# Moving masks, sigmoids and squares within the output pass of a gated recurrence

**Trace summary.** One profiled execution on the slowest core, in us unless ns is written; L12 is line 12 of the kernel. 1 busy time (PEld: TensorE's weight loads), 2 busy tenths in 40 slices (PEclk: granted clock), 3 DMA queues, 4 the chain that ended last, 5 costly groups with the idle time before them and its releaser, 6 DMA issues.

```text
span 1435.8 us, 18991 instructions; the slowest of 8 cores (1422.0 to 1435.8 us)
## 1 busy us (share of the span) xinstructions
PE 1273.9 (89%) x7608; PEld 611.8 (43%) x7608; DVE 779.0 (54%) x1275; ACT 530.8 (37%) x930; POOL 264.4 (18%) x244
## 2 busy tenths in 40 slices
PE   0898999988677689899999996698999999999996
PEld 0444555443334244444444442244444444444442
DVE  2861111256667683444333334999636465474698
ACT  0444777665656653552222221244131201203100
POOL 0007250023233341024443332000000000000000
PEclk9999999999888889999999998999999999999998
DMA  9511004001010042472234205201532131130122
GB/s 201 157 65 41 14 26 61 1 15 23 8 23 8 15 89 59 67 162 33 33 41 58 35 30 140 51 30 30 89 53 36 30 59 30 30 55 5 44 88 103
DMA packets 41064, 76.75 MB, mean 53 GB/s; under 512 B 2448, under 2 KB 25360, under 8 KB 39952
## 3 DMA queue, kind: packets, MB, share of 16 engines
q0 software_dynamic: 30480, 39.85, 18.6%
q1 hardware_dynamic: 10496, 35.69, 7.4%
HBM read 106.99 MB, written 8.39 MB: 80 GB/s over the span
## 4 chain that ended last, share of the span: by engine, by line
PE 66%; DVE 19%; ACT 6%; DMA 4%; issue 4%; POOL 1%; SPq 0%; DVEq 0%; POOLq 0%; ACTq 0%
PE pp L1026 14%; PE pp L987 12%; PE pp L1037 10%; PE pp L992 6%; PE pp L810 4%; DVE big L1296 4%; PE pp L733 3%; DMA big<-x 3%; ACT big L1047 3%; DVE big L1487 3%; PE pp L702 3%; PE pp L730 2%; PE pp L706 2%; PE pp L745 2%; PE pp L807 2%
## 5 line engine op out<-in xcount | busy, mean ns | idle before, releaser
L1047 ACT ACTIVATE big<-pp 128x512 f32<-128x512 f32 (+4 forms) x610 | 387.2, 652 | 661.2 <-PE pp L1026 266.5
L1296 DVE TENSOR_TENSOR big<-pp,big 128x512 f32<-128x512 f32 (+2 forms) x496 | 321.1, 656 | 352.9 <-PE pp L992 153.1
L1026 PE MATMUL pp<-big 128*128 128x512 bf16 x1024 | 227.3, 383 | 0.0
L1037 PE MATMUL pp<-big 128*128 128x512 bf16 x1024 | 222.9, 380 | 0.0
L987 PE MATMUL pp<-big 128*128 128x512 bf16 x768 | 181.4, 379 | 1.2 <-ACT big L1047 1.2
L1037 PEld LDWEIGHTS pp<-big 128*128 128x128 bf16 x1024 | 100.4, 98 | 121.6 <-issue 1.3
L1026 PEld LDWEIGHTS pp<-big 128*128 128x128 bf16 x1024 | 100.5, 99 | 119.8 <-issue 3.3
L810 PE MATMUL pp<-big 128*128 128x512 bf16 x512 | 128.2, 401 | 7.2 <-ACT big L1047 7.2
L987 PEld LDWEIGHTS pp<-big 128*128 128x128 bf16 x768 | 75.1, 98 | 91.7 <-issue 1.3
L992 PE MATMUL pp<-big 128*128 128x512 bf16 x384 | 98.6, 379 | 0.0
L620 POOL TENSOR_TENSOR big<-big 128x512 bf16<-128x512 f32 (+1 forms) x64 | 79.0, 1255 | 58.0 <-DVE big L1391 57.9
(11 more groups left out here) (104 smaller groups left out, 1222.6 us busy)
## 6 DMA issues: line engine op xcount, KB each, us to landing
big<-x SPq DMA_DIRECT2D x32, 512.0 KB, 13.7
big<-w_ff POOLq DMA_DIRECT2D x16, 1024.0 KB, 8.3
y<-big SPq DMA_DIRECT2D x16, 512.0 KB, 2.6
big<-w_mg POOLq DMA_DIRECT2D x8, 768.0 KB, 9.3
big<-lnp SPq DMA_DIRECT2D x8, 512.0 KB, 6.4
big<-w_hgs POOLq DMA_DIRECT2D x16, 256.0 KB, 5.6
big<-nab SPq DMA_DIRECT2D x8, 448.0 KB, 3.5
big<-w_na POOLq DMA_DIRECT2D x3, 1024.0 KB, 16.8
```

Source lines behind the costliest of these rows:

```text
L1026: pe.go(e.matmul(out=bk, lhsT=w1[g % 2][:, kc, fb * 128:(fb + 1) * 128], rhs=x1T[:, kc, tb * 512:(tb + 1) * 512], start=(kc == 0), stop=(k ...
L1037: pe.go(e.matmul(out=bk, lhsT=hT[g_ % 3][:, fb, i * 128:(i + 1) * 128], rhs=w2[g_ % 3][:, fb, hf * 512:(hf + 1) * 512], start=(g_ == g and ...
L1047: act.go(e.activation(out=out, in_=in_, func=func, scale=scale), s)
L1296: dve.go(e.tensor_tensor(out=out, in0=in0, in1=in1, op=op), s)
```

**Timings so far.**

| | before |
|---|---|
| median of three runs | 1437.54 us |
| profiled execution, its own time | 1437.03 us |
| its span, slowest core | 1435.8 us |
| spans of the 8 cores | 1422.0 to 1435.8 us |
| TensorE busy | 1273.9 us (89%) |
| VectorE busy | 779.0 us (54%) |
| ScalarE busy | 530.8 us (37%) |
| chain that ended last, TensorE | 66% of the span |
| chain that ended last, VectorE | 19% |
| chain that ended last, ScalarE | 6% |

**Task.**

```python
q = silu(hq);  v = hi
f = lb + (1 - lb) * sigmoid(fpre);  k = (1 - lb) * sigmoid(-fpre);  g = log(f)   # for each direction
b = cumsum(g)                                    # within a chunk of 64
a = einsum('bhtk,bhtsk,bhsk->bhts', qt, decay, kt)          # masked to the chunk and direction
o = einsum(a, vt) + einsum(qt * exp(b), state)
state = exp(b_last) * state + einsum(kt * exp(b_last - b), vt)
o = o_fwd + o_bwd
o = o * rsqrt(mean(square(o), axis=-1) + 1e-6)
o = o * norm_g * silu(hog)
```

**Modification.** On VectorE, the two cumulative sums of the next head's forward direction no longer stand ahead of the masks, but one behind each of the first two masks; the scaled keys and the backward sums move back by one or two masks. On ScalarE, the four evictions of the next backward forget gate come directly after the SiLU of the output gate, ahead of the exponentials (hg_X). hg_norm is split in two: hg_sq takes the four squares, hg_rms the logarithm and exponential. The squares of block 0 stand ahead of the fourth sigmoid, and the rest is put in a new order. TensorE's and GpSimd's lists are untouched; no operation is added or left out.

```diff
-            def hg_norm(h, b):
+            def hg_sq(h, b):
...
                     act.go(e.activation(out=junk[:, q, :], in_=bk[:, q * 128:(q + 1) * 128], func=AF.Square,
                                         accum_out=ssq[B % 2][:, q:q + 1]), a_sq if q == 3 else None)
+
+            def hg_rms(h, b):
+
+                B = 4 * h + b
                 act.wait_ge(a_sq, B + 1)
...
                 if h < 3:
-                    hg_X(h + 1, 0, 0)
-                    hg_X(h + 1, 0, 1)
                     for n in range(4):
+                        if n == 3:
+                            hg_sq(h, 0)
                         hg_evict(HGB, h + 1, n)
-                    hg_G(h + 1, 1, 0)
-                    hg_G(h + 1, 1, 1)
-                    hg_norm(h, 0)
-                    hg_G(h + 1, 1, 2)
-                    hg_G(h + 1, 1, 3)
+                    hg_rms(h, 0)
+                    for j in range(2):
+                        hg_G(h + 1, 1, 2 * j)
+                        hg_G(h + 1, 1, 2 * j + 1)
+                        hg_X(h + 1, 0, j)
                     hg_E(h + 1, 0, 0)
+                    hg_sq(h, 1)
+                    hg_rms(h, 1)
                     hg_X(h + 1, 1, 0)
-                    hg_norm(h, 1)
+                    hg_E(h + 1, 0, 1)
                     hg_X(h + 1, 1, 1)
-                    hg_E(h + 1, 0, 1)
                     hg_E(h + 1, 1, 0)
+                    hg_sq(h, 2)
+                    hg_rms(h, 2)
                     hg_E(h + 1, 1, 1)
-                    hg_norm(h, 2)
                     hg_ktok(h + 1, 0)
...
-                if more:
-                    hg_scan(h + 1, 0, 0)
-                    hg_scan(h + 1, 0, 1)
                 for m in range(8):
                     hg_mask(h, m)
-                    if more and m in (1, 2):
-                        hg_kt(h + 1, 0, m - 1)
+                    if more and m < 2:
+                        hg_scan(h + 1, 0, m)
                     if m == 3:
                         hg_on(h, 0)
                     if more and m in (3, 4):
-                        hg_scan(h + 1, 1, m - 3)
+                        hg_kt(h + 1, 0, m - 3)
+                    if more and m in (4, 5):
+                        hg_scan(h + 1, 1, m - 4)
                     if m == 5:
                         hg_y(h, 0)
                         hg_on(h, 1)
-                    if more and m in (5, 6):
-                        hg_kt(h + 1, 1, m - 5)
+                    if more and m in (6, 7):
+                        hg_kt(h + 1, 1, m - 6)
```

More of the change, by code:

```diff
@@ L1192, in act_program @@
                 if h >= 1:
-                    hg_norm(h - 1, 3)
+                    hg_sq(h - 1, 3)
+                    hg_rms(h - 1, 3)
                 for x in hg_alpha(h):
@@ L1224, in act_program @@
                             hg_evict("mq", h, n)
-                        hg_norm(h, b)
+                        hg_sq(h, b)
+                        hg_rms(h, b)
             def mem_exp(k):
```

**Forecast.** Engines wait for one another in turn, nearly all of each pass on the chain that ended last. Gain 11.4 less 4 given back, 7.4 us, makes about 1430 us; 8 of 10 cases between 1424 and 1438.5.

**After the run.** Run time went down by 0.53%.

| | before | after |
|---|---|---|
| median | 1437.54 us (three runs, 1435.78 to 1438.41) | 1429.37 us (five runs, 1427.32 to 1429.59) |
| ratio to before | | 0.9947, 95% interval 0.9933 to 0.9962 |
| profiled execution, its own time | 1437.03 us | 1428.58 us |
| span, slowest core | 1435.8 us | 1427.5 us |

Faster by 8.2 us by these medians, or 0.5% by the ratio. A fourth run of the kernel before took 1435.46 us; with it the median before is 1436.66 us and the gain 7.3 us. Runs in which the cores of one die or of both showed a lower clock and took longer are left out of every comparison, here and in the experiments.

A forecast was written before the change was run, and what follows sets the result against it.

The forecast's parts named there:

- The early masks: Second and third head: with the first mask ahead of the sums, outputs, projections and fourth sigmoid start up to 5.7 us earlier.
- Nothing gained in the first head: First head: the sums are already done when the first masks wait for TensorE, so no gain there.
- The second half of a pass: After the fourth sigmoid: later keys, backward sums and exponentials lengthen it by 1 to 2 us in three heads, 4 us together.
- The reason that was priced: Last scaled keys stand behind the last mask; 1 to 2 us per head, from mask (0.68 us) and keys (1.23 us).
- What the prediction named without a price: Second half of a pass: the backward sums and the exponentials also come later; no separate size given.
- The dropped table load: ScalarE: SiLU straight to sigmoid saves one 1.28 us table load per pass, but in the shadow of the projections.
- The way to the other side: Keys, transposition, next table load 3 us later per pass, two more loads each, early gain halved: near 1443 us; slower, chance 0.11.

**Why the prediction was right.**

The time forecast was 1430 us, and 1429.37 us was measured. The main cause was the one argued: in the second and third head the first masks no longer wait for the next head's cumulative sums, and TensorE starts the outputs and the projections between them at once. With the sums put back ahead of the masks, and nothing else undone, the kernel took 1442 and 1446 us; with the masks moved ahead alone, in the kernel before, it took 1424.8 to 1429.0 us. That the sum came out so close is luck: two sizes were off in opposite directions.

A pass is read in two parts here. The first runs from the head's first state (a copy on VectorE that opens its chain of states) to the end of the fourth sigmoid (the last eviction of the next head's backward forget gate), the second from there to the next head's first state.

- **The early masks, put at 5.7 us in each of two heads, 11.4 in all.** Mechanism right, size too small. The first part fell from 45.83 to 38.48 us in the second head and from 45.92 to 38.47 in the third, 14.8 us in all. In each the first mask came 5.7 us earlier, as argued. The rest is TensorE's pace, which the prediction left out: idle for 5 us before the outputs, TensorE ran the next 6 us at a mean granted clock of 0.62, and one projection took 3.28 us; without the gap the clock stayed at 1.00 and the same projection took 1.89 us. From the first output to the fourth sigmoid that made 8.75 us for 10.9 and 11.1; half a microsecond was lost again, as the first projection was still running when the first mask was done.
- **Nothing gained in the first head, whose sums ran in a wait.** Right: its first part took 52.27 us before and 52.34 after.
- **The second half of a pass, put at 1 to 2 us longer in each of three heads, 4 in all.** Too small: 2.8, 1.8 and 2.9 us, 7.5 in all. The reason that was priced, the last keys behind the last mask, was wrong: with those keys one mask earlier the transposition came no sooner (19.24 us after the start of the fourth sigmoid, for 19.08), since it then waited for the gated output (hg_y). What the prediction named without a price, the later sums and exponentials, is where the loss lies. The two forward keys (1.22 us each) and their exponentials used to be done ahead of the fourth sigmoid; now they stand between it and the first backward sum, which comes 8.48 us after the sigmoid's start for 5.66. From that sum to the transposition the path got 0.8 us shorter, so 2.0 us are lost in each pass. The other 1.5 us in all lie between the transposition and the next first state, where the granted clock was 0.70 before and 0.59, 0.70 and 0.58 in the three passes after. With keys and exponentials left at their old places, and the masks alone moved, the second part took 22.1 to 22.8 us, against 22.2 before and 24.0 to 25.2 after. Which of keys and exponentials costs how much was not taken apart.
- **The dropped table load, expected in the shadow.** Half right. By itself the load is covered, but the exponentials that it served were not: with the masks moved alone, they and their load held the sigmoids back, by 2.3 us in the second and in the third pass where the clock stayed up. That gain and the loss behind the sigmoid cancel: the three heads came to 202.5 us with the masks alone and to 203.5 with the whole change, so ScalarE's new order adds nothing that shows in the time.
- **The way to the other side: 3 us lost behind the sigmoid in every pass, two more table loads for the squares between sigmoids, and half the early gain.** The first came nearly true, with 1.8 to 2.9 us. The loads did not come: none stands between the sigmoids and the squares. The squares did gain: put back behind the fourth sigmoid they cost 1.02 us in each of the three passes. The Trainium skill, "ScalarE: Activation LUTs", section "Table sets: the hidden batching unit", says that cheap functions are in every set; it does not name the square among them, and this trace shows only that squares between two sigmoids needed no load. The Trainium skill, same page, section "What ACT_TABLE_LOAD costs", gives about 1.28 us for a load and 1.38 for a drain, 2.66 in all for a switch of sets. The load agrees, 1.28 us here, but the next instruction began 1.31 us after the end of the fourth sigmoid, so no drain shows, and the rows decide.

14.8 less 7.5 and less 0.1 in the first head is 7.2 us; the forecast had 11.4 less 4, or 7.4. What the medians have beyond that (7.3 or 8.2 us, with or without a fourth run of the kernel before) was not located in a stage. Ahead of the first head's first state the cores took 304 to 307 us before and 303 to 310 after, and behind the fourth head's 906 to 919 and 906 to 914, so it is within the scatter between cores.

**What to carry to other kernels.**

Work for the next stage that stood ahead of what another engine waited for was paid twice here, in its own time and in the clock that the idle engine had afterwards; put it behind the first thing that is waited for. Work pushed back must land in a stretch that has room for it: here half of the gain was lost again, because the keys and their exponentials moved from a stretch where VectorE idled into the path from the fourth sigmoid to the next head. A mark that occurs once per stage, such as the first state of a head, shows parts of a microsecond in every core, where the whole time scatters by several.

**What the runs showed of the hardware.**

- TensorE's clock moved single stages by more than the smaller edits did. In the changed kernel the distance from the second to the third head was 62.4 to 62.5 us on six cores and 64.1 on two. The difference lies between the transposition and the next first state: 5.5 us at a granted clock of 0.70 or 0.71 on the six, 7.1 us at 0.54 on the two. The squares moved a pass by 1.0 us, and the last keys the path to the transposition by less than 0.2.
- The clock did not fall alike on all cores. With the masks moved alone, the second pass held TensorE up twice, by 0.91 and 1.02 us; the projection behind that took 1.90 us on four cores and, in the row of another, 3.34 us at a granted clock of 0.55.
- Two sums took 2.91 us in the second head, where GpSimd was multiplying states from 414.80 to 417.33 us beside them, and 2.33 us in the first (350.69), where it only issued a DMA. That it is GpSimd that slows them was not tried.
